# Four reorderings in a two-layer hybrid decoder step: ScalarE's order in the state-space mixer, page-number reads, slot matmuls of the experts, and the sums of one cache batch

### Which function is being tuned?

```python
def ssd_chunk_step(state, xs, a_heads):      # layer 0, scanned over chunks of 128 tokens
    x, dt, bm, cm = xs
    cum = jnp.cumsum(dt * a_heads, axis=1)
    ...
    y = y + jnp.einsum('btgn,bgrpn->btgrp', cm, state) * jnp.exp(cum)[..., None]
    to_end = jnp.exp(cum[:, -1:] - cum)
    new_state = state * jnp.exp(cum[:, -1])[..., None, None] + jnp.einsum('bsgrp,bsgn->bgrpn', xdt * to_end[..., None], bm)
    return new_state, y
# in ssd_mixer, behind the scan:
    y = y.reshape(...) * jax.nn.silu(z)
    y = y * lax.rsqrt(jnp.mean(y * y, -1, keepdims=True) + 1e-5)
    return y @ w_out, new_conv_state, new_state

def nsa_compress(kv_cmp, pos_w):             # layer 1, over the cached pages
    blocks = kv_cmp.reshape(bsz, s // NSA_BLOCK, NSA_BLOCK, 2, NSA_KV_HEADS, NSA_HEAD_DIM)
    w = jax.nn.softmax(pos_w.astype(jnp.float32), axis=1).astype(kv_cmp.dtype)
    kvc = jnp.einsum('bnlckd,clk->bnckd', blocks, w)
    return kvc[:, :, 0], kvc[:, :, 1]

def moe(h, router_w, router_bias, w_gate, w_up, w_down):
    ...
    for e in range(N_EXPERTS):
        hid = jax.nn.silu(h @ w_gate[e]) * (h @ w_up[e])
        out = out + gate[..., e:e + 1] * (hid @ w_down[e])
    return out

def layer_tail(x, mix, p_i, ...):
    h = layer_norm(DEEPNORM_ALPHA * x + mix, ln1_g, ln1_b)
    h = layer_norm(DEEPNORM_ALPHA * h + moe(h, ...), ln2_g, ln2_b)
    return h + jax.nn.sigmoid(h @ ple_gate) * (p_i @ ple_proj)
```

### Which lines change?

It moves work and adds or drops none. (1) In the mixer ScalarE scales the decode states of a pair before it empties the z bank, for pairs 1 to 14; the last large SiLU comes at pair 14 instead of 15, and the Square of the decode tokens after the last scaling. (2) SyncE reads the 16 page numbers of batches 0 and 1 after the experts' last matmul instead of ahead of it. (3) The second and third of the slot matmuls of an expert pair are issued within the up pass instead of between the transpose and the down pass. (4) The four sums of cache batch 0 go from the start of the attention block into the embedding gate of layer 0.

```diff
--- before.py
+++ after.py
@@ -475,19 +475,21 @@
                         for h in (2 * i, 2 * i + 1):
                             act.wait_ge(seg_done, h + 1)
                             A(dec[:, h % 4, :], dec[:, h % 4, :], ACT.Exp, scale=-1.0).then_inc(exp_done, 1)
-                        if i < JX - 1:
-                            take_z(i + 1)
-                        if i == NPAIR - 1:
-                            silu_z(2)
-                            act.wait_ge(s_gated, 1)
-                            A(zs[:, :, SEQ:T], cv[:, 0:JX, SEQ:T], ACT.Square).then_inc(s_sq, 1)
+                        if i == 0:
+                            take_z(1)
                         for t in (2 * i, 2 * i + 1):
                             scale_state(t)
+                        if 1 <= i < JX - 1:
+                            take_z(i + 1)
                         if i == 8:
                             silu_z(0)
                         if i == 11:
                             square(0)
                             square(1)
+                        if i == JX - 2:
+                            silu_z(2)
+                    act.wait_ge(s_gated, 1)
+                    A(zs[:, :, SEQ:T], cv[:, 0:JX, SEQ:T], ACT.Square).then_inc(s_sq, 1)
                     square(2)
                     act.wait_ge(w_done, NH)
                     root(0)
@@ -1024,8 +1026,6 @@
                             else:
                                 sp.wait_ge(down_done, n1 + i + 1)
                             load_unit(sp, L, n, unit(n))
-                        if L == 0:
-                            page = [page_number(sp, n) for n in range(2 * NPG)]
                         if L == 1:
                             sp.dma_start(O["win_old"], I["cache_win"][:, 1:, :]).then_inc(win_out, 16)
 
@@ -1039,6 +1039,7 @@
                         sp.wait_ge(down_done, n1 + NP2)
                         overflow(sp, over_load)
                         if L == 0:
+                            page = [page_number(sp, n) for n in range(2 * NPG)]
                             load_cmp(sp, 0, page)
                             sp.wait_ge(sc_done, n8 + 8 * NP2)
                             for c in range(2):
@@ -1164,12 +1165,14 @@
                             landed(6 * i + 2)
                             landed(6 * i + 3)
                             for k in range(KD):
-                                if i < NP2 - 2 and k == KD - 2:
-                                    if i == 0:
+                                if i < NP2 - 2 and k >= KD - 3:
+                                    if k == KD - 3 and i == 0:
                                         pe.wait_ge(r_slots, 6 * L + 6)
-                                    else:
+                                    elif k == KD - 3:
                                         pe.wait_ge(acc_ok, n8 + 8 * (i - 1) + 7)
-                                    slot_token(i + 2, 0, ob[1], T)
+                                    slots = slot_token(i + 2, k - (KD - 3), ob[1], T)
+                                    if k == KD - 1:
+                                        slots.then_inc(r_idx, 1)
                                 for s in range(2):
                                     last = mm(hb[1][s * CAP:(s + 1) * CAP, :], xg[:, k, s * CAP:(s + 1) * CAP],
                                               unit(6 * i + 2 + s)[:, k * FF:(k + 1) * FF], start=k == 0, stop=k == KD - 1)
@@ -1215,9 +1218,6 @@
                             if i < NP2 - 1:
                                 turn_rows(i + 1)
                             turn(i)
-                            if i < NP2 - 2:
-                                slot_token(i + 2, 1, ob[1], T)
-                                slot_token(i + 2, 2, ob[1], T).then_inc(r_idx, 1)
                             down(i)
 
                         def over_experts(e):
@@ -1524,6 +1524,10 @@
                             V.scalar_tensor_tensor(ev[:, 0:T], rs[:, 0, :], ev[:, T + 1:T + 2], ev[:, 0:T], ALU.mult, ALU.add).then_inc(e_evac, 1)
                             if m >= 1:
                                 finish(m - 1)
+                            if L == 0 and 2 <= m < 6:
+                                i1 = cmp_sum(V, 0, m - 2)
+                                if m == 5:
+                                    i1.then_inc(c_used, 1)
                         finish(KD - 1)
 
         tail(0)
@@ -2013,9 +2017,6 @@
                         cmp_sum(V, b, 2)
                         cmp_sum(V, b, 3).then_inc(c_used, 1)
 
-                    for a in range(4):
-                        i1 = cmp_sum(V, 0, a)
-                    i1.then_inc(c_used, 1)
                     V.memset(kcx[:], 0.0)
                     i1 = V.memset(vx[:], 0.0)
                     dve_step(dve, i1)
```

### What did one profiled run look like?

The page is one execution under the profiler, slowest core; times in us unless marked ns, Lnnn a source line. Parts: engine busy times, 40 slices in busy tenths (PEclk is TensorE's granted clock), DMA queues, the critical chain, the costliest instruction groups (busy, mean ns, idle before and its releaser), DMA issues. The chain is left out here.

```text
span 1107.5 us, 15015 instructions
## 1 busy us (share of the span) xinstructions
PE 1029.6 (93%) x5267; PEld 638.4 (58%) x5267; DVE 497.1 (45%) x1473; ACT 304.6 (27%) x784; POOL 170.3 (15%) x163
## 2 busy tenths in 40 slices
PE   7999998699999999998898999679999999998986
PEld 5788776588764444443477875245874444443455
DVE  1769898582531111110297997482162111111136
ACT  2212688910321111111141015372051111110133
POOL 0000002410000000000154745362000000000032
PEclk9899999899999999999999999799998999998999
DMA  9654699579439999999956965957965999999974
GB/s 320 209 178 185 169 277 284 186 240 399 178 109 410 426 428 428 425 427 427 361 223 245 393 217 159 347 194 295 427 278 186 417 427 427 426 428 426 426 304 196
DMA packets 89538, 346.33 MB, mean 313 GB/s; under 512 B 14771, under 2 KB 52659, under 8 KB 72403
## 3 DMA queue, kind: packets, MB, share of 16 engines
q1 hardware_dynamic: 82202, 321.94, 74.9%
q10 hardware_dynamic: 5240, 16.03, 3.8%
q0 software_dynamic: 2016, 7.34, 1.7%
HBM read 330.61 MB, written 23.04 MB: 319 GB/s over the span
## 5 line engine op out<-in xcount | busy, mean ns | idle before, releaser
L1460 DVE TENSOR_TENSOR acc<-acc,mo 128x264 f32<-128x264 f32 x64 | 27.5, 429 | 232.1 <-PE mo L1206 231.3
L1157 PE MATMUL mh<-expert_ring,x_packed 128*64 128x512 f32 x384 | 91.6, 633 | 8.8 <-DMA expert_ring<-in_moe_w_gate 8.8
L516 PE MATMUL ss<-xT,expert_ring 128*128 128x264 f32 x384 | 91.9, 401 | 7.1 <-DMA expert_ring<-in_ssd_w_in 7.1
L1196 PE MATMUL mo<-expert_ring,gates_and_hidden 128*64 128x512 f32 x384 | 85.0, 595 | 3.7 <-ACT gates_and_hidden L1306 3.7
L516 PEld LDWEIGHTS ss<-xT,expert_ring 128*128 128x128 f32 x384 | 75.2, 198 | 21.1 <-issue 7.8
L1174 PE MATMUL mh<-expert_ring,x_packed 128*64 128x512 f32 x384 | 87.1, 597 | 0.0
L1347 POOL DMA_INDIRECT x_rows_packed<-x_rows,slot_token_int x14 | 13.4, 959 | 466.3 <-DVE slot_token_int L1428 466.3
L1705 PE MATMUL na<-xT,expert_ring 128*128 128x264 f32 (+1 forms) x336 | 75.4, 387 | 3.4 <-PEq L1010 3.0
L1705 PEld LDWEIGHTS na<-xT,expert_ring 128*128 128x128 f32 (+1 forms) x336 | 62.5, 187 | 16.2 <-issue 3.7
L1157 PEld LDWEIGHTS mh<-expert_ring,x_packed 128*64 128x64 f32 x384 | 30.2, 146 | 67.4 <-issue 67.4
L528 PE MATMUL ss<-xT,expert_ring 128*128 128x264 f32 x256 | 62.9, 400 | 4.0 <-ACT expert_ring_b L409 4.0
(11 more groups left out here) (419 smaller groups left out, 1839.2 us busy)
## 6 DMA issues: line engine op xcount, KB each, us to landing
expert_ring<-in_moe_w_down SPq DMA_DIRECT2D x24, 2048.0 KB, 23.6
expert_ring<-in_moe_w_gate SPq DMA_DIRECT2D x24, 2048.0 KB, 20.5
expert_ring<-in_moe_w_up SPq DMA_DIRECT2D x20, 2048.0 KB, 24.0
expert_ring<-in_ssd_w_in SPq DMA_DIRECT2D x9, 2048.0 KB, 7.6
expert_ring<-in_cmp_pages SPq DMA_DIRECT2D x40, 256.0 KB, 4.6
expert_ring_b<-in_moe_w_gate SPq DMA_DIRECT2D x4, 2048.0 KB, 20.9
expert_ring_c<-in_moe_w_gate SPq DMA_DIRECT2D x4, 2048.0 KB, 25.6
expert_ring<-in_moe_w_up SPq DMA_DIRECT2D x8, 1024.0 KB, 7.2
```

The lines of the kernel that those rows point to most:

```text
L516: last = mm(pt[m % 4][:, 0:T], wc[:, k, ((m - 1) % 4) * P:((m - 1) % 4 + 1) * P], xT[:, k, :], start=k == 0, stop=k == KD - 1)
L1157: last = mm(hb[0][s * CAP:(s + 1) * CAP, :], xg[:, k, s * CAP:(s + 1) * CAP], unit(6 * i + s)[:, k * FF:(k + 1) * FF], start=k == 0, stop= ...
L1196: last = mm(ob[2 + a][s * CAP:(s + 1) * CAP, :], ht[:, k, s * CAP:(s + 1) * CAP], unit(6 * i + 4 + s)[:, o:o + 512], start=k == 0, stop=k ...
L1460: V.tensor_tensor(acc[:, d, :], acc[:, d, :], sc_bank[d % 4][:, 0:T], ALU.add).then_inc(acc_ok, 1)
```

### How long did it take before?

| | |
|---|---|
| time, median of 3 | 1109.31 us (1107.8 to 1112.84) |
| profiled execution's own time, and its span | 1109.31 us, 1107.5 us |
| busy: TensorE, VectorE, ScalarE, GpSimd | 1029.6 us (93%), 497.1 us (45%), 304.6 us (27%), 170.3 us (15%) |
| HBM traffic over the span | 319 GB/s |
| mixer, 0 to 270 us: TensorE, VectorE, ScalarE busy | 247.71, 182.53, 121.17 us |
| experts of layer 0, 350 to 540 us: TensorE busy, DMA share | 181.60 us, 1.01 |
| attention's first stage, 600 to 650 us: TensorE, VectorE busy, DMA share | 49.60 us, 45.70 us, 1.03 |

### Did it help?

The kernel now needs 0.81% more time.

The change makes the kernel slower: 1118.32 us (median of 6 runs, 1116.94 to 1122.78) against 1108.55 us (1105.94 to 1112.84). The ratio is 1.0081, 95% interval 1.0061 to 1.0099, which is 9.0 us (0.0081 x 1108.55); the two medians are 9.8 us apart, which lies inside that interval. The profiled execution took 1118.43 us, its span is 1116.7 us.

What follows compares the result with a forecast made beforehand. Each moved piece counts only where its engine paces its stage; transfers pace the expert loops. Tail of layer 0 6 + mixer 2 + experts 0 = 8 us, less perhaps 1 to 2 us; predicted 1116 us, range 1109 to 1122.

Steps and rivals of the forecast that it cites:

- Sixteen reads take about 9 us and the pages land 4 us late: Tail of layer 0: SyncE's reads, 0.56 us each, delay page issue to about 554; pages land near 563, VectorE wants them at 558.86.
- The wait for the pages and the sums, less VectorE's 2.7 us of idle time, make the block end 6 us late (4.1 + 4.6 - 2.7): Tail of layer 0: late pages plus 4.60 us of batch 0 sums, against VectorE's idle 1.82 and 0.89 us, cost 6 us.
- The 4.6 us that VectorE saves in the attention block turn into a wait: Attention block: VectorE starts 4.6 us lighter, but its 4.39 us wait for batch 2, issued after SyncE's reads, grows instead.
- The rival: VectorE's 4.60 us saved carry through the compression chain, key pages come earlier, reads cost little: about 1104 us; chance of faster 0.12.
- 1 to 2 us less of page waits in the attention stage: Attention stage: page waits perhaps shrink by 1 to 2 us, taken off the 8 us sum.
- Net 2 us in the mixer: End of state-space mixer: SiLU before the last exponentials, 2.43 us scaling before the Square, against earlier GpSimd gating: +2 us.
- TensorE's 4.89 us of idle time: End of the state-space mixer: TensorE stood idle 4.89 us, by the forecast for the squares of the decode tokens.
- Net 0 in the expert loops, a few tenths of a us a pair: Both expert loops: two small matmuls lengthen the up pass of pairs 0 to 5, vanishing in 8.8 us of gate-weight waits.

### Why was the prediction right, and which of its terms were off?

The prediction was 1116 us (1109 to 1122) and slower with a chance of 0.64; measured were 1118.3 us, ratio 1.0081 (1.0061 to 1.0099). The main cause, which it named, is in the tail of layer 0: SyncE's page-number reads now stand ahead of the page transfers that VectorE waits for, VectorE's four sums of batch 0 were put behind that wait, and both draw on the same 2.7 us that VectorE had to spare. With these two alone the kernel took 1.0051 times as long (1.0030 to 1.0072), 5.7 us; with the reads alone it took 1.0006 times as long (0.9978 to 1.0035), with the sums alone 1.0012 (0.9987 to 1.0038). The second cause is ScalarE's new order in the mixer, 1.0031 alone (1.0007 to 1.0055), 3.4 us. The moved slot matmuls alone give 0.9997 (0.9968 to 1.0026).

- *Sixteen reads take about 9 us and the pages land 4 us late.* Right but for 0.6 us. The first page transfer moved from 545.39 to 559.82, of which 5.35 us is the stage's own lateness; 9.1 us are left, 0.57 us a read. VectorE's wait for the pages is 4.74 us, where 4.1 were forecast.
- *The wait for the pages and the sums, less VectorE's 2.7 us of idle time, make the block end 6 us late (4.1 + 4.6 - 2.7).* The mechanism is right, the size is too large: the block's start went from 5.35 to 10.16 us behind, so 4.8 us. The missing term is that VectorE's four multiplies by the position weights took 6.26 us before, beside GpSimd's additions of squares, and 4.63 us once they start behind them; with it the sum is 4.74 - 1.63 + 4.6 - 2.7 = 5.0 us. The Trainium skill, "SBUF — State Buffer", section "SBUF: two separate sides", says that a VectorE instruction with two inputs in SBUF and a GpSimd instruction that reads SBUF use a shared pair of ports, which one of them holds for its whole instruction. The trace agrees in that both engines were slower side by side: GpSimd's own last six additions went from 6.78 us (5.18 + 1.60) to 5.07 us (4.33 + 0.74). That is also why the reads alone cost nothing: 4.0 us of waiting, less 1.6 us of faster multiplies, fits into the 2.7 us.
- *The 4.6 us that VectorE saves in the attention block turn into a wait.* Right. Batch 2 is multiplied 17.4 us after the block's start, against 17.9 us before; SyncE issues its transfer after that block's own reads, 4.5 us into the block (600.95 - 596.44, and 590.80 - 586.28 before). The rival, that the saving carries through and the kernel gets faster, falls: with the sums alone moved, VectorE's wait for batch 2 grew from 4.39 to 8.23 us.
- *1 to 2 us less of page waits in the attention stage.* Not borne out. The stage took TensorE 218.6 us instead of 217.3 us, while it took 218.0 to 218.7 us in four kernels that differ from the one before only in other stages. So no gain shows, and the 1.3 us more is within what profiles of the same code differ by. The granted clock in the stage's first 14 us was 0.83 instead of 1.00, and it may have its part in the 1.3 us; but the longer wait at the block's border (11.15 instead of 2.96 us) is not shown to be its cause, for the clock was 0.88 in three other kernels whose wait was 2.95 or 2.96 us.
- *Net 2 us in the mixer: the large SiLU now precedes the last exponentials and a scaling precedes the Square of the decode tokens, while GpSimd's gating starts earlier.* Mis-sized: 3.1 us by the layer norm behind the mixer, 4.1 us in the kernel with this part alone, which took 3.4 us longer. The gating did not start earlier (213.87 against 213.93 us). TensorE's 4.89 us of idle time were not a wait for the Square itself, which was done 2.6 us before they ended, but for GpSimd's sum of those squares, which stood behind the gating; now the sum waits for the Square, which ends at 219.75. The forecast did not charge that scaling the states ahead of emptying the only z bank makes TensorE wait longer for the bank (6.3 against 4.0 us), and it only named, and did not size, the table load between the two last groups of exponentials. With the order of the scaling alone the layer norm came 1.6 us late; it varies by 1.5 us between profiles with an unchanged mixer. The Trainium skill, "ScalarE: Activation LUTs", section "What ACT_TABLE_LOAD costs", gives 1.283 us for a load and 1.38 us more for draining; the trace shows 1.28 us for the load and no gap of 1.38 us beside it: the activation behind the load starts 0.01 us after its end, and by the measured rows a load here costs 1.28 us.
- *Net 0 in the expert loops, a few tenths of a us a pair.* The net is right within the noise: with the slot matmuls alone moved, the kernel took 0.9997 times as long (0.9968 to 1.0026). The term is larger than forecast: a pair went from 27.40 to 28.35 us, 0.95 us each. The matmuls used to run while the down pass waited for ScalarE's copy; now that wait is 0.69 instead of 0.23 us. Six pairs make 5.7 us a layer, and the waits for gate weights, 5.0 us in layer 0 and 3.8 us in layer 1, fell to 0.2 us in both together. The loop of layer 0 took 224.9 us from its first gate pass to its last scatter, against 223.0 us before and 223.0 to 224.6 us in all kernels with unmoved slot matmuls; the stage that ends at pair 7 of layer 1 took 230.0 instead of 232.3 us, against 230.2 to 232.3 us. Neither difference is clear of that spread.

The three parts measured by themselves give 5.7 us (reads and sums), 3.4 us (ScalarE's order) and -0.3 us (slot matmuls), 8.8 us together, where the whole change took 9.0 us; each of the three is known to some 2 to 3 us only. Of the stages in the traces, two changed by more than profiles of the same code differ: the tail of layer 0 by 4.8 us and the mixer by 3.1 us. The forecast's 8 us, from which it took 1 to 2 us again, came near in part by luck, because its errors went against each other: 1.2 us too much in the tail, at least 1.1 us too little in the mixer, and a gain in the attention stage that did not come.

### What carries over to other kernels?

Idle time of an engine can be spent once: two moves into the slack of one stage, neither of which cost anything measurable alone, cost 5.7 us together here (3.3 to 8.0 us by the interval; in the traces 4.5 us at the block's border, where they cost -0.4 and 1.6 us alone). So add up what all parts of a change put into the same idle time before pricing any of them. An instruction that only reads a number into a register is worth its 0.57 us when it stands between a release and the transfer it allows, and nothing when it stands in the queue's own waiting time. Also put down what two engines cost each other when they run side by side: a later start of one of them gave 1.6 us back here. And work taken off an engine that waits next for a transfer returns as a longer wait, as long as that transfer is issued at the same moment.

### What did the runs show of the hardware?

- A wait can cost TensorE more than its length, but not always. Behind a wait of 3.58 us the gate pass of pair 6 in layer 1 took 9.75 us at a mean granted clock of 0.72, so part of it ran at 1.2 GHz; without the wait it took 7.04 us at 1.00, which is 2.4 GHz. In four other traces it took 8.45 to 8.78 us behind waits of 3.3 to 3.7 us, in one 7.09 us at 1.00 behind a wait of 3.91 us. The length of the wait alone does not tell which it will be.
- A read of a page number into a register of SyncE takes 0.57 us (9.1 us for 16), and every transfer behind it is issued that much later.
- A table load on ScalarE takes 1.28 us, and the activation behind it starts 0.01 us after its end.
- VectorE's multiplies of 128x1024 values take 1.16 us each with GpSimd at rest (4.63 us for four) and on average 1.56 us (6.26 us for four) where they begin beside its additions.
